# Weight stream in 8 MB transfers with 64 KB rows, a ring of two halves, and the second norm's factor applied behind the FFN's products

## The diff under test

Transfers get eight slots (8 MB) each, so that a partition's row is 64 KB and a whole transfer is contiguous in HBM; the first 16 slots come in groups of 2, 2, 4, 4, 4 and the last 18 in 4, 4, 2, 2 and six singles. The ring has 16 slots, which is two transfers; space for it comes from a smaller mixer region and a smaller scratch area for DMA. The FFN's input is the transposed residual sum with the gain only: the factor 1/rms of each token is applied in the Silu and in the product of gate and up. The post-norm's gain rows are spread by TensorE during the last output product, and multiplied in column by column before the factor is known.

```diff
-RING = 14
-GROUP = 2
-TAIL = (1,) * 10
-TURNS = 4
+RING = 16
+HEAD = (2, 2, 4, 4, 4)
+GROUP = 8
+TAIL = (4, 4, 2, 2) + (1,) * 6
+TURNS = 1
+SCRATCH = 512
 LEAST, STEP = 3, 8
-FREE = 178
+FREE = 146
...
-    sizes = [GROUP] * ((n_slots - sum(TAIL)) // GROUP) + list(TAIL)
+    sizes = [*HEAD] + [GROUP] * ((n_slots - sum(HEAD + TAIL)) // GROUP) + [*TAIL]
...
-        mixers = sb("mixers", [P, 7552])
+        mixers = sb("mixers", [P, 7040])
...
-        a_tmp = part(BW)[OWN]
...
+        a_tmp = g_tmp[:, 1, :]
...
-                    turn = g % TURNS
+                    turn = (g - len(HEAD)) % TURNS
...
             root(N_O, mean_sq_ready, 2, RMS_EPS, OWN)
+            for c in range(DC):
+                act.wait_ge(x2_shifted, c + 1)
+                copy(x2_split[HI, c, :], psum[HI, 4 + c, 0:HW]).then_inc(x2_moved, 1)
             root(N_X2, mean_sq_ready, 3, RMS_EPS, OWN)
             act.wait_ge(rstd_ready, N_X2 + 1)
-            for c in (0, 1):
-                nc.scalar.activation(h_tok[OWN, c * NW:c * NW + NW], x[OWN, c * NW:c * NW + NW], ACT.Copy,
-                                     scale=rstd[OWN, N_X2:N_X2 + 1]).then_inc(h2_act, 1)
...
-                nc.scalar.activation(f_gate[:, j % 2, :], f_gate[:, j % 2, :], ACT.Silu).then_inc(silu_ready, 1)
+                nc.scalar.activation(f_gate[:, j % 2, :], f_gate[:, j % 2, :], ACT.Silu,
+                                     scale=rstd[OWN, N_X2:N_X2 + 1]).then_inc(silu_ready, 1)
...
+            o_stats = n_stats[0]
+
+            def gained(c):
+
+                dve.wait_ge(post_spread, 1)
+                dve.wait_ge(stats_ready, o_stats + c + 1)
+                V.tensor_tensor(o_sb[:, c, :], o_sb[:, c, :], psum[LO, 4 + c, :], ALU.mult).then_inc(o_gained, 1)
+
+            def x2(c):
+                dve.wait_ge(o_gained, c + 1)
+                V.scalar_tensor_tensor(out=x[OWN, c * NW:c * NW + NW], in0=o_sb[:, c, :], scalar=rstd[OWN, N_O:N_O + 1],
+                                       in1=x[OWN, c * NW:c * NW + NW], op0=ALU.mult, op1=ALU.add).then_inc(x2_ready, 1)
+
+            def x2_transposed(r):
+                dve.wait_ge(x2t_done, r + 1)
+                gain = vecs[:, V_FPRE + 8 * r:V_FPRE + 8 * r + 8].unsqueeze(2).to_broadcast([P, 8, CHUNK])
+                V.tensor_tensor(x2t[:, 8 * r:8 * r + 8, :], psum[:, r, :].rearrange("p (k t) -> p k t", k=8), gain,
+                                ALU.mult).then_inc(x2t_ready, 1)
+
             for c in range(DC):
                 dve.wait_ge(o_hi, c + 1)
                 V.tensor_tensor(o_sb[:, c, :], psum[LO, c, :], o_tmp[:, c % 2, :], ALU.add).then_inc(o_summed, 1)
+                if c:
+                    gained(c - 1)
                 dve.wait_ge(o_summed, c + 1)
                 add_stats(N_O, c, OWN, o_sb[:, c, :])
             moments(N_O, DC, OWN)
+            gained(DC - 1)
             inverse_root(N_O, OWN)
-            dve.wait_ge(post_spread, 1)
-            for c in range(DC):
-                V.scalar_tensor_tensor(out=o_sb[:, c, :], in0=o_sb[:, c, :], scalar=rstd[OWN, N_O:N_O + 1],
-                                       in1=psum[LO, 4 + c, :], op0=ALU.mult, op1=ALU.mult).then_inc(o_scaled, 1)
-            for c in range(DC):
-                dve.wait_ge(o_scaled, c + 1)
-                V.tensor_tensor(x[OWN, c * NW:c * NW + NW], x[OWN, c * NW:c * NW + NW], o_sb[:, c, :],
-                                ALU.add).then_inc(x2_ready, 1)
+            for c in range(DC - 1):
+                x2(c)
+            x2_transposed(0)
+            x2(DC - 1)
+            x2_transposed(1)
+
...
-            for c in (2, 3):
-                V.tensor_scalar(h_tok[OWN, c * NW:c * NW + NW], x[OWN, c * NW:c * NW + NW], rstd[OWN, N_X2:N_X2 + 1],
-                                None, ALU.mult).then_inc(h2_dve, 1)
...
-                V.tensor_tensor(f[:, j % 2, :], f_gate[:, j % 2, :], f_up[:, j % 2, :], ALU.mult).then_inc(f_ready, 1)
+                V.scalar_tensor_tensor(out=f[:, j % 2, :], in0=f_up[:, j % 2, :], scalar=rstd[OWN, N_X2:N_X2 + 1],
+                                       in1=f_gate[:, j % 2, :], op0=ALU.mult, op1=ALU.mult).then_inc(f_ready, 1)
...
+                if n == DC - 1:
+
+                    pe.wait_ge(gate_summed, 4 * DC)
+                    pe.wait_ge(y_summed, 4 * DC)
+                    for c in (0, 1, 3):
+                        mm(psum[LO, 4 + c, :], sel[:, R_POST + c, :], rows[:, :], start=True, stop=True)
                 pe.wait_ge(merged_t_ready, n + 1)
+                if n == DC - 1:
+                    mm(psum[LO, 6, :], sel[:, R_POST + 2, :], rows[:, :], start=True, stop=True).then_inc(post_spread, 1)
...
-    for s in [*range(0, single, TURNS * GROUP), *range(single, len(stream))]:
-        n = TURNS * GROUP if s < single else 1
+    alone = [(s, n) for s, n, _ in fetches(len(stream)) if n != GROUP]
+    blocks = [(s, TURNS * GROUP) for s in range(sum(HEAD), len(stream) - sum(TAIL), TURNS * GROUP)]
+    parts = []
+    for s, n in sorted(alone + blocks):
         parts.append(np.stack([shared[name][i] for name, i in stream[s:s + n]], axis=1).reshape(n * P, SLOT))
...
-    nc = bacc.Bacc("TRN2", target_bir_lowering=False, num_devices=CORES)
+    nc = bacc.Bacc("TRN2", target_bir_lowering=False, num_devices=CORES,
+                   dynamic_dma_scratch_size=SCRATCH)
```

More of the change, by code:

```diff
@@ L190, in block_program @@
         cmap = cmap_region[:, :].rearrange("p (g n) -> p g n", g=DC)
-        h2t = cmap_region[:, 0:KT * CHUNK].rearrange("p (k t) -> p k t", k=KT)
-        mixers = sb("mixers", [P, 7552])
+        x2t = cmap_region[:, 0:KT * CHUNK].rearrange("p (k t) -> p k t", k=KT)
+        mixers = sb("mixers", [P, 7040])
         taken = [0]
@@ L288, in block_program @@
         merged_t_done, merged_t_ready = sem("merged_t_done"), sem("merged_t_ready")
-        o_hi, o_summed, post_spread, o_scaled, x2_ready = (
-            sem(n) for n in ("o_hi", "o_summed", "post_spread", "o_scaled", "x2_ready"))
-        h2_dve, h2_act, h2t_done, h2t_ready = sem("h2_dve"), sem("h2_act"), sem("h2t_done"), sem("h2t_ready")
+        o_hi, o_summed, post_spread, o_gained, x2_ready = (
+            sem(n) for n in ("o_hi", "o_summed", "post_spread", "o_gained", "x2_ready"))
+        x2t_done, x2t_ready = sem("x2t_done"), sem("x2t_ready")
         gu_hi, gu_summed, silu_ready, f_ready = (
@@ L465, in _ @@
             root(N_O, mean_sq_ready, 2, RMS_EPS, OWN)
-            root(N_X2, mean_sq_ready, 3, RMS_EPS, OWN)
-            act.wait_ge(rstd_ready, N_X2 + 1)
-            for c in (0, 1):
-                nc.scalar.activation(h_tok[OWN, c * NW:c * NW + NW], x[OWN, c * NW:c * NW + NW], ACT.Copy,
-                                     scale=rstd[OWN, N_X2:N_X2 + 1]).then_inc(h2_act, 1)
             for c in range(DC):
@@ L474, in _ @@
                 copy(x2_split[HI, c, :], psum[HI, 4 + c, 0:HW]).then_inc(x2_moved, 1)
+            root(N_X2, mean_sq_ready, 3, RMS_EPS, OWN)
+            act.wait_ge(rstd_ready, N_X2 + 1)
             def halves(c):
@@ L919, in _ @@
             output_product(DC - 1)
[L922 to L926, removed]
             for c in range(DC):
                 pe.wait_ge(x2_ready, c + 1)
[L930 to L937, removed]
                 for i in range(4):
@@ L940, in _ @@
                     last = transpose(psum[:, c // 2, (k % 8) * CHUNK:(k % 8) * CHUNK + CHUNK],
-                                     h_tok[OWN, k * P:k * P + P], ident[OWN, OWN])
+                                     x[OWN, k * P:k * P + P], ident[OWN, OWN])
                 if c % 2:
-                    last.then_inc(h2t_done, 1)
-            pe.wait_ge(h2t_ready, 2)
+                    last.then_inc(x2t_done, 1)
+            for c in range(DC):
+                mm(psum[HI, 4 + c, 0:HW], ident[OWN, OWN], x[OWN, c * NW + HW:c * NW + NW],
+                   start=True, stop=True).then_inc(x2_shifted, 1)
+            pe.wait_ge(x2t_ready, 2)
             def gate_or_up(c):
@@ L951, in gate_or_up @@
                     pe.wait_ge(x2_moved, c + 1)
-                product(4 + c % 3, h2t)
+                product(4 + c % 3, x2t)
             def transposed_f(j):
@@ L1062 @@
     stream, _ = weight_stream()
-    parts, single = [], len(stream) - len(TAIL)
-    for s in [*range(0, single, TURNS * GROUP), *range(single, len(stream))]:
-        n = TURNS * GROUP if s < single else 1
+    alone = [(s, n) for s, n, _ in fetches(len(stream)) if n != GROUP]
+    blocks = [(s, TURNS * GROUP) for s in range(sum(HEAD), len(stream) - sum(TAIL), TURNS * GROUP)]
+    parts = []
+    for s, n in sorted(alone + blocks):
         parts.append(np.stack([shared[name][i] for name, i in stream[s:s + n]], axis=1).reshape(n * P, SLOT))
```

## What the kernel has to compute

```python
D_MODEL = 2048; SEQ = 512; D_FF = 5632
    h = rms_norm(x, norm_mix_pre[l])
    z = h @ w_in[l]
    # y_a .. y_d: gMLP, sliding-window attention, pooling, conv mixers of z, each projected to D_MODEL
    merged = jax.nn.sigmoid(h @ w_gate[l, 0] + b_gate[l, 0]) * y_a
    ...
    x = x + rms_norm(merged @ w_o[l], norm_mix_post[l])
    h2 = rms_norm(x, norm_ffn_pre[l])
    gu = h2 @ w_ffn_in[l]
    f = (jax.nn.silu(gu[..., :D_FF]) * gu[..., D_FF:]) @ w_ffn_out[l]
    x = x + rms_norm(f, norm_ffn_post[l])
```

## Where the time went without the edit

| | |
|---|---|
| time, median of 3 runs | 787.78 us (787.19 to 789.0) |
| profiled execution | 785.82 us, span of its slowest core 784.0 us (all cores 781.7 to 784.0) |
| TensorE | busy 574.0 us, 73% |
| VectorE, ScalarE | busy 127.7 us (16%), 88.2 us (11%) |
| DMA | 265.65 MB, mean 339 GB/s; the weight queue's packets take 97.7% of 16 engines' span |
| chain that ended last | DMA 74%, PE 22%, DVE 2%, ACT 1% |
| mean granted TensorE clock | 0.927 to 0.935 of full speed |

### Profiler output for the unedited kernel

The page is one execution under the profiler, slowest core; times in us unless marked ns, Lnnn a source line. Parts: engine busy times, 40 slices in busy tenths (PEclk is TensorE's granted clock), DMA queues, the critical chain, the costliest instruction groups (busy, mean ns, idle before and its releaser), DMA issues.

```text
span 784.0 us, 6142 instructions; the slowest of 8 cores (781.7 to 784.0 us)
## 1 busy us (share of the span) xinstructions
PE 574.0 (73%) x2633; PEld 226.2 (29%) x2633; DVE 127.7 (16%) x293; ACT 88.2 (11%) x158; POOL 3.2 (0%) x9
## 2 busy tenths in 40 slices
PE   2999997766768776776787685675765775776676
PEld 2354532221222222222233231322222231323234
DVE  3019430310040022004711001010101000000011
ACT  2001241110110021012121000010100000000011
POOL 1000000000000000000000000000000000000000
PEclk9999999998998999998889889999999999899999
DMA  8999999999999999999999999999999999999995
GB/s 258 348 344 345 344 349 344 345 345 334 348 344 350 349 340 349 346 343 339 347 345 347 344 346 346 344 342 343 345 347 344 347 344 347 344 345 346 339 335 201
DMA packets 19944, 265.65 MB, mean 339 GB/s; under 512 B 2223, under 2 KB 2223, under 8 KB 3149
## 3 DMA queue, kind: packets, MB, share of 16 engines
q1 hardware_dynamic: 19584, 263.73, 97.7%
q10 hardware_dynamic: 333, 1.53, 0.7%
HBM read 264.72 MB, written 0.52 MB: 338 GB/s over the span
## 4 chain that ended last, share of the span: by engine, by line
DMA 74%; PE 22%; DVE 2%; ACT 1%; issue 0%; SPq 0%; DVEq 0%
DMA ring<-weights 74%; PE psum L770 9%; PE psum L748 7%; PE psum L757 2%; PE psum L973 2%; PE psum L925 0%; PE psum L764 0%; DVE ht_region L669 0%; ACT mixers L349 0%; DVE x L673 0%; DVE stats L517 0%; PE psum L940 0%; DVE h_tok L644 0%; PE psum L805 0%; PE psum L831 0%
## 5 line engine op out<-in xcount | busy, mean ns | idle before, releaser
L770 PE MATMUL psum<-ring,cmap_region 128*64 128x512 f32 x704 | 174.1, 642 | 77.1 <-DMA ring<-weights 75.0
L770 PE MATMUL psum<-ring,ht_region 128*64 128x512 f32 x576 | 152.4, 643 | 49.9 <-DMA ring<-weights 49.9
L973 PE MATMUL psum<-ring,mixers 128*64 128x256 f32 x704 | 90.6, 415 | 35.4 <-DMA ring<-weights 20.3
L770 PEld LDWEIGHTS psum<-ring,cmap_region 128*64 128x64 f32 x704 | 54.5, 146 | 191.1 <-issue 129.3
L770 PEld LDWEIGHTS psum<-ring,ht_region 128*64 128x64 f32 x576 | 44.1, 145 | 146.6 <-DMA ring<-weights 74.6
L349 ACT ACTIVATE mixers<-psum 64x512 f32<-64x512 f32 (+3 forms) x66 | 34.6, 527 | 404.3 <-PE psum L770 337.3
L973 PEld LDWEIGHTS psum<-ring,mixers 128*64 128x64 f32 x704 | 55.2, 150 | 67.9 <-ACT mixers L349 21.3
L748 PE MATMUL psum<-ring,ht_region 128*128 128x512 f32 (+1 forms) x160 | 62.9, 552 | 2.5 <-DMA ring<-weights 1.7
L637 DVE TENSOR_TENSOR g_sum<-psum,g_tmp 64x512 f32<-64x512 f32 x16 | 10.9, 683 | 212.6 <-ACT g_tmp L349 212.6
L701 DVE TENSOR_TENSOR mixers<-psum,mixers 64x512 f32<-64x512 f32 x11 | 7.5, 682 | 230.0 <-ACT mixers L349 230.0
L757 PE MATMUL psum<-ring,mixers 128*64 128x512 f32 x128 | 33.9, 683 | 10.0 <-ACT mixers L349 6.7
(11 more groups left out here) (118 smaller groups left out, 174.3 us busy)
## 6 DMA issues: line engine op xcount, KB each, us to landing
ring<-weights SPq DMA_DIRECT2D x120, 2048.0 KB, 37.2
ring<-weights SPq DMA_DIRECT2D x9, 1024.0 KB, 13.3
x<-x_window SPq DMA_DIRECT2D x1, 1024.0 KB, 8.7
cmap_region<-pool_map ACTq DMA_DIRECT2D x1, 1024.0 KB, 14.3
ring<-weights SPq DMA_DIRECT2D x4, 256.0 KB, 9.8
out<-h_tok SPq DMA_DIRECT2D x2, 256.0 KB, 2.1
vecs<-vectors ACTq DMA_DIRECT2D x1, 410.0 KB, 8.9
rows<-spread_rows ACTq DMA_DIRECT2D x1, 60.0 KB, 11.2
```

The source lines that it names most:

```text
L770: last_mm = mm(psum[half, bank, :], lhs[:, k, OWN], slot[:, i * NW:i * NW + NW], start=k == 1 or (k == 0 and bias_row is None), stop=k >= ...
L973: last_mm = mm(psum[half, c, 0:HW], f_t[:, j % 2, i, :], slot[:, at:at + HW], start=j == 0 and i == 0, stop=j == FC - 1 and i == SLOT_KT - 1)
```

## A guess before measuring

The prediction took the weight stream to bound the kernel, with TensorE following it. Its terms, -10 + 6 + 1 = -3 us on 788 us, gave 785 us, range 774 to 797.

## Timing with the edit

Change in run time: +6.5%.

The changed kernel takes 840.05 us (median of 5 runs, 838.69 to 846.78), against 788.81 us for the kernel before, measured beside it: a ratio of 1.0652, 95% interval 1.064 to 1.0665. It is 6.5% slower; the longest of the five runs fell into a slower state of the chip and does not enter the ratio. In the profiled execution the slowest core spans 836.7 us instead of 784.0, and the mean granted TensorE clock of the cores is 0.808 to 0.838 instead of 0.927 to 0.935.

A forecast was written before the change was run, and what follows sets the result against it.

The forecast's parts named there:

- -10 (longer rows): Weight stream: rows of 64 KB instead of 16 KB save a fixed cost per row, 10 us gained.
- 6 (norm): Group holding the norm: about 29 to 30 us of waits against 24.3 us of transfer, queue empty 5 to 7 us.
- 1 (start): Start of the kernel: gaps in the stream add about 1 us.
- 0 (other halves): Groups other than the norm's: about 18 us of TensorE each, which fit, so nothing was added.
- what bounds the kernel: Whole kernel: the weight stream sets the time, at about 345 GB/s in 16 KB rows; TensorE follows and waits.
- the halves have less slack: Ring of two halves: the next 8 MB (24.3 us) are asked for only when the eight slots before are used.
- Its alternative, that longer rows gain nothing: Weight stream: rows beyond 16 KB gain nothing and the pause stays, 795 us; chance of slower 0.38.
- the clock as the cause by itself: TensorE, rival in the experiments: its lower clock makes the loss, 815 us or more with only landing by halves; no chance given.

## Afterwards

### Why the prediction was wrong

**The main cause.** The ring of two halves empties the DMA queue. SyncE may ask for the next 8 MB only when all eight slots of a half are used, and TensorE may begin a half only when all of it has landed. With exactly these two waits put onto the old two-slot transfers of 16 KB rows the kernel took 836.67 us, 1.0606 times the time before; with the two-slot transfers and the old waits in the otherwise changed kernel it took 787.46 us, 0.9996 times. The changed kernel itself stands at 840.05 us, 1.0652 times. It needs both waits: release by halves alone took 790.33 us, landing by halves alone 800.64 us. With the release alone TensorE follows the landings closely: behind the projections and away from the norm it was through a half 4 to 12 us after the half's last landing, while most of the other half's 24 us of transfers was still queued. With the landing alone each used pair of slots goes back to the queue at once. Together they leave TensorE one interval for a half, less what a refill needs to get going.

**How the time adds up.** Eight slots follow the eight before them in 24.45 us when the queue is never empty (mean of the 26 intervals between slots 16 and 231 with two-slot transfers). In the changed kernel the same 26 intervals sum to 685.4 us instead of 635.7, which is 49.7 of the 51.2 us between the profiled spans of these two kernels (836.7 and 785.5). Of these, 38.8 - 24.45 = 14.3 us lie in the interval after the half that holds the projections, 45.5 - 24.45 = 21.1 us in the one after the half that holds the norm, and the remaining 14.3 us in the 24 other intervals (25.05 us each). The forecast had been the sum -10 (longer rows) + 6 (norm) + 1 (start) + 0 (other halves) us.

**Right: what bounds the kernel, and that the halves have less slack.** The prediction said that the weight stream bounds the kernel and that a pause of TensorE which starved nothing before would now empty the queue at the norm. It did. Its alternative, that longer rows gain nothing, held as well, but the 795 us that it gave for this case used the same small pauses and is 45 us short.

**Wrong: 10 us gained by 64 KB rows.** The prediction read 333 GB/s for the single slots at the end against 344 in mid-stream as a cost per row, and counted on a faster stream with longer rows. There is no such gain. With half of the products left out, so that little but the norm holds a half up, 8 MB in 64 KB rows landed every 24.56 us, against 24.45 us in 16 KB rows. And the changed kernel's own last slots, in rows of 8 and 16 KB, came at 361 GB/s on its slowest core, while the other cores, whose spans are 4 to 16 us shorter, were finishing. So the 333 GB/s was no measure of a cost that longer rows save; what made it is not shown. The Trainium skill's HBM Reference, Specifications (TRN2), states that the two NeuronCores of a memory domain share its bandwidth, about 358 GB/s for each. The trace agrees in that from 650 to 700 us, with all cores reading, the slowest core moved 344 GB/s with two-slot transfers, 336 in the changed kernel and 346 with half of the products left out; that one core alone would go faster was not tried here.

**Wrong in size: the pause at the norm, 6 us forecast, 21.1 measured.** The half landed at 402.2 us and was used up at 440.9: 38.6 us, where 29 to 30 were forecast. The other half had landed at 425.9, so the queue stood empty for 15.0 us, where 5 to 7 were forecast (29 to 30 less 24.3 is rather 5 to 6). The refill then took 30.5 us from issue to landing, 6.1 more than the 24.45 of a full queue: this term the forecast did not have. Of the 38.6 us the branch products up to the output product took 9.9 (forecast 7.7), the output product 8.3 (8.8), the norm 15.2 (9) and the two FFN slots 5.05 (about 4). The norm, from 420.6 us, the end of the output product, to 435.8, is hardly less than the 15.7 us before. The change did take the second statistics off the path: from the first scaled residual to the FFN it is 7.9 us instead of 12.2. But from the end of the output product to the first scaled residual it is 7.3 us instead of the 3.5 to the scaling pass of before. The change put a pass with the gain of the column before between the sum and the statistics of each column, and VectorE goes through these three back to back, behind TensorE:

```profile
421.24 0.68 DVE L680 TENSOR_TENSOR ht_region<-psum,mixers 64x512 f32<-64x512 f32 x1 [0.31 <-ACT mixers L351]
421.84 0.67 DVE L665 TENSOR_TENSOR ht_region<-ht_region,psum 64x512 f32<-64x512 f32 x1
422.44 0.68 DVE L516 BATCH_NORM_STATS2 stats<-ht_region 64x6 f32<-64x512 f32 x1
...
432.24 0.69 DVE L675 TENSOR_TENSOR cmap_region<-psum,vecs 128x512 f32<-128x512 f32 x1 [0.78 <-PE psum L945]
```

(VectorE's timeline in the changed kernel: start us, us, operation; sum of a column, gain of the column before, statistics, then the last transposed part.) TensorE's products that move the upper halves, 3.60 us, also stand ahead of the first FFN product: its last input is ready at 432.9 us, and it starts at 435.8.

**Wrong in size: the start, 1 us forecast, 14.3 measured.** The half with the projections landed at 87.9 us and was used up at 121.9, 34.0 us later. The other half had landed at 111.9, so the queue was empty for 10 us before the refill was even asked for. The prediction named this gap without working it out. After the wait for the landing the first sixteen matrix records of the half took 10.08 us, the next thirty-two 15.95 us; the granted clock was 0.50 (the lower level, 1.2 GHz) from 87.1 to 93.9 us, after a wait of TensorE. In the kernel before, TensorE works without a wait from 75 to 100 us, at a granted clock of 1.00, and thirty-two such records took 13.93 us:

```profile
64.03 13.93 PE psum L748 x32
```

At that rate the 48 records would have taken 20.9 us instead of 26.0, so the slower products make 5.1 of the 34.0 us. Without them it would still be 28.9 us, more than an interval.

**Wrong: that the other halves fit.** The forecast put nothing on the other halves, comparing about 18 us of TensorE with 24.3 us of transfer. The fit is tighter. A refill that finds the queue empty or about to run out mostly lands 28.7 us or more after its issue (27.1 once), so it has to be issued about 28.7 - 24.45 = 4.3 us before the other half has landed, and a half has about 20 us. The ordinary halves (slots 32 to 215, without the norm's half and the one behind it) were used up 15.8 to 22.4 us after landing, 19.4 in the mean. Those that took 21.1 to 22.4 us were followed by intervals of 26.1 to 27.4 us; two with 20.5 and 21.0 us kept 24.3. One of the late ones, used up in 21.3 us (chain that ended last, changed kernel):

```profile
723.13 13.35 PE psum L781 x48
...
739.03 5.38 PE psum L982 x32
744.42 28.87 DMA ring<-weights
```

Its first 48 records ran at a mean granted clock of 0.64 from 723 to 731 us; in the run with filler products in TensorE's waits 48 such records took 10.52 us, at a granted clock of 1.00. Between the two groups 2.5 us went by on ScalarE and VectorE.

**Rival that fell: the clock as the cause by itself.** The cores' mean granted clock fell from 0.927 to 0.935 before to 0.808 to 0.838. In the run with only the landing wait by halves it was as low, 0.790 to 0.828, and the kernel lost 1.5%. In two runs of the kernel before, four of the cores had a mean granted clock of 0.81 to 0.85, and it took 787.73 and 788.80 us. A low clock costs when a half's time is on the edge, as in the half above; how much of the 14.3 us in the ordinary intervals it makes stays open. Filling TensorE's waits with other products did not shorten them (304.7 us for twelve, against 301.9), but the filler also held TensorE up.

**What stays open.** Some intervals last 25 to 27.5 us although the refill was asked for 6 to 11 us ahead; they mostly follow a late one. They appear with both kinds of rows, and no run tells why.

### What to carry to other kernels

Before making transfers larger, ask what the larger unit does to the time at which the next one can be asked for: a ring in two halves leaves its user one interval minus the refill's start-up, and the longest pause of the user, not its mean share of 73%, must fit in it. If large rows are wanted, keep the release or the landing fine, since release by halves alone cost 0.4%, landing by halves alone 1.5%, and both together 6.1%. The lower rate at the end of the stream was no measure of a row's cost here; measure the form of transfer alone, with its user made cheap.

### What the runs showed of the hardware that was not expected

- In the changed kernel 8 MB into a queue that had run empty took 28.7 and 30.5 us to land (with four transfers of 2 MB and the waits by halves 28.2 us, from the issue of the last), 4.3 and 6.1 us more than the 24.45 us at which eight slots follow one another in a full queue.
- Rows of 16 KB and of 64 KB gave the same stream rate, 24.45 and 24.56 us for 8 MB with eight cores reading.
- In the profiled executions a TensorE that worked in bursts of eight slots was granted 0.79 to 0.85 of its clock, one fed in pairs 0.89 to 0.935, at the same work; but in single other runs of the kernel before, which feeds it in pairs, four of the cores were at 0.81 to 0.85 too.
